# Inverses of 64x64 triangular blocks: turns on VectorE, the sum in PSUM, products on 32x32 array tiles

## What was changed

Level 0 needs no separate round on VectorE any more: mask and `XT` of a chunk follow at once on its `LOW`. `X` is no longer kept by subtraction: it stands in `bank[2g+1]`, begun with a product of two unit matrices (64x512, two matmuls a chunk), and each level's `X T1` is added to it in PSUM by TensorE (`start=False`); the masks are now negative, so that sums take the place of differences. ScalarE copies `X` out of PSUM after each level. `XT` is no longer a product in levels 0 to 4: up to there `X` consists of 32x32 diagonal blocks, and VectorE turns them (`transpose`, which turns each 32x32 block by itself). All products of levels 0 to 4 are cut into four 32x32 matmuls instead of two of 64x64, for the four diagonal blocks, on four tiles of the array. Level 5 has its three products of 64x64 as before. A chunk's product is 32 matmuls of the program where it was 16; a level is 8 products where it was 12.

```diff
+        def quarters_done(n, quartered):
+
+            return 4 * min(n + 1, quartered) + 2 * max(0, n + 1 - quartered)
...
+            for lv in range(6):
+                for g in range(NT):
+                    act.wait_ge(xn_mm, quarters_done(lv * NT + g, 5 * NT))
+                    act.activation(X[g], packed(bank[2 * g + 1][:, :]), ACT.Copy).then_inc(x_sb, 1)
...
                 ins.then_inc(t1_sb, 1)
+                dve.wait_ge(t1_sb, 2 * g + 1)
+                dve.tensor_tensor(T1[g], LOW[g], all_heads("level"), ALU.mult).then_inc(t1_sb, 1)
+                dve.wait_ge(t1_sb, 2 * g + 2)
+                dve.tensor_tensor(XT[g], all_heads("eye"), T1[g], ALU.add).then_inc(xt_sb, 1)
 
             def mask_low(lv, g):
...
+                dve.wait_ge(xt_sb, (lv - 1) * NT + g + 1)
+                dve.wait_ge(t1_mm, quarters_done((lv - 1) * NT + g, 4 * NT))
+                dve.tensor_tensor(T1[g], packed(bank[2 * g][:, :]), all_heads("level", lv * HD), ALU.mult).then_inc(t1_sb, 1)
+
+            def improve_turned(lv, g):
+                if lv < 5:
+                    dve.wait_ge(x_sb, lv * NT + g + 1)
+                    dve.transpose(R(4 + g), R(g)).then_inc(xt_sb, 1)
                 else:
...
-            def improve(lv, g):
-                if lv == 0:
-                    dve.wait_ge(t1_sb, NT + g + 1)
-                    dve.tensor_tensor(XT[g], all_heads("eye"), T1[g], ALU.subtract).then_inc(xt_sb, 1)
-                else:
-                    dve.wait_ge(xn_mm, 2 * ((lv - 1) * NT + g) + 2)
-                    dve.tensor_tensor(X[g], X[g], packed(bank[2 * g][:, :]), ALU.subtract).then_inc(x_sb, 1)
...
-            def small_products(dst, left, right, signal):
+            def small_products(dst, left, right, signal, add=False, size=HD):
 
                 for h in range(NH):
-                    for half in range(2):
-                        ps = slice(HD * half, HD * half + HD)
-                        ins = mm(dst[ps, h * HD:(h + 1) * HD], left[ps, h, :], right[ps, h, :], start=True, stop=True)
+                    for i in range(P // size):
+                        at = i * size % HD
+                        ps, cs = slice(size * i, size * i + size), slice(at, at + size)
+                        ins = mm(dst[ps, h * HD + at:h * HD + at + size], left[ps, h, cs], right[ps, h, cs], start=not add, stop=True,
+                                 skip_group_check=True)
...
+            for g in range(NT):
+                pe.wait_ge(t1_sb, 2 * g + 1)
+                pe.wait_ge(inv_sb, g + 1)
+                for half in range(2):
+                    ps = slice(HD * half, HD * half + HD)
+                    mm(bank[2 * g + 1][ps, :], const("eye")[ps, :], eye[ps, :, :], start=True, stop=True, skip_group_check=True)
+                pe.wait_ge(t1_sb, 2 * g + 2)
+                small_products(bank[2 * g + 1], T1[g], eye, xn_mm, add=True, size=SG)
+            for lv in range(1, 6):
+                size = SG if lv < 5 else HD
+                for g in range(NT):
+                    pe.wait_ge(x_sb, (lv - 1) * NT + g + 1)
+                    small_products(bank[2 * g], LOW[g], X[g], t1_mm, size=size)
                 for g in range(NT):
                     n = lv * NT + g
                     pe.wait_ge(t1_sb, NT + n + 1)
...
+                    pe.wait_ge(xt_sb, n - NT + 1)
+                    small_products(bank[2 * g + 1], XT[g], T1[g], xn_mm, add=True, size=size)
+                    if lv == 5:
+                        small_products(bank[2 * g], T1[g], XT[g], xt_mm)
```

More of the change, by code:

```diff
@@ L92, in constants @@
         s = 2 ** k
-        c[:, CONST_AT["level"] + k * HD:CONST_AT["level"] + (k + 1) * HD] = ((r64 // s) % 2 == 1) & (c64 // s == r64 // s - 1)
-    c[:, CONST_AT["level"]:CONST_AT["level"] + HD] = (c64 % 2 == 1) & (r64 == c64 - 1)
+        c[:, CONST_AT["level"] + k * HD:CONST_AT["level"] + (k + 1) * HD] = -1.0 * (((r64 // s) % 2 == 1) & (c64 // s == r64 // s - 1))
+    c[:, CONST_AT["level"]:CONST_AT["level"] + HD] = -1.0 * ((c64 % 2 == 1) & (r64 == c64 - 1))
     put("eye", r64 == c64)
@@ L977, in _ @@
                 act.activation(XTF[g][HD:P, :, 0:HD], ones[HD:P, None, 0:HD].to_broadcast([HD, NH, HD]), ACT.Copy, scale=0.0)
-                act.wait_ge(t1_sb, g + 1)
+                act.wait_ge(t1_sb, 2 * g + 1)
                 for j in range(2):
@@ L1589, in _ @@
                 ins.then_inc(t1_sb, 1)
+                dve.wait_ge(t1_sb, 2 * g + 1)
+                dve.tensor_tensor(T1[g], LOW[g], all_heads("level"), ALU.mult).then_inc(t1_sb, 1)
+                dve.wait_ge(t1_sb, 2 * g + 2)
+                dve.tensor_tensor(XT[g], all_heads("eye"), T1[g], ALU.add).then_inc(xt_sb, 1)
             def mask_low(lv, g):
-                if lv == 0:
-                    dve.wait_ge(t1_sb, g + 1)
-                    src = LOW[g]
+                dve.wait_ge(xt_sb, (lv - 1) * NT + g + 1)
@@ L1595, in mask_low @@
+                dve.wait_ge(t1_mm, quarters_done((lv - 1) * NT + g, 4 * NT))
[4 more added lines that the diff above has]
+                    dve.transpose(R(4 + g), R(g)).then_inc(xt_sb, 1)
                 else:
-                    dve.wait_ge(t1_mm, 2 * ((lv - 1) * NT + g) + 2)
+                    dve.wait_ge(xt_mm, 2 * g + 2)
@@ L1597, in mask_low @@
                     src = packed(bank[2 * g][:, :])
-                dve.tensor_tensor(T1[g], src, all_heads("level", lv * HD), ALU.mult).then_inc(t1_sb, 1)
-            def improve(lv, g):
-                if lv == 0:
-                    dve.wait_ge(t1_sb, NT + g + 1)
-                    dve.tensor_tensor(XT[g], all_heads("eye"), T1[g], ALU.subtract).then_inc(xt_sb, 1)
-                else:
-                    dve.wait_ge(xn_mm, 2 * ((lv - 1) * NT + g) + 2)
-                    dve.tensor_tensor(X[g], X[g], packed(bank[2 * g][:, :]), ALU.subtract).then_inc(x_sb, 1)
@@ L1608, in improve_turned @@
[L1608 to L1615, removed]
                     for half in range(2):
                         ps = slice(half * HD, half * HD + HD)
-                        ins = dve.tensor_tensor(XTF[g][ps, :, ps], XT[g][ps, :, :], src[ps, :, :], ALU.subtract)
+                        ins = dve.tensor_tensor(XTF[g][ps, :, ps], XT[g][ps, :, :], src[ps, :, :], ALU.add)
@@ L1619, in improve_turned @@
                     ins.then_inc(xt_sb, 1)
-            for lv in range(6):
+            for lv in range(1, 6):
                 for g in range(NT):
                     mask_low(lv, g)
-                    if lv == 0:
-                        improve(0, g)
                 if lv == 5:
@@ L1628, in _ @@
                 for g in range(NT):
-                    if lv:
-                        improve(lv, g)
                     improve_turned(lv, g)
```

## The program it belongs to

```python
def step(state, inp):
    r_t, w_t, k_t, v_t, kk_t, a_t = inp
    s_kk = jnp.einsum('bhvk,bhk->bhv', state, kk_t)
    state = (state * w_t[:, :, None, :]
             - s_kk[..., None] * (kk_t * a_t)[:, :, None, :]
             + v_t[..., None] * k_t[:, :, None, :])
    return state, jnp.einsum('bhvk,bhk->bhv', state, r_t)
```

## Baseline

| | us |
|---|---|
| three runs | 2615.58, 2616.45 (median), 2621.53 |
| span of the profiled execution | 2612.8 |
| TensorE busy in the span | 2474.0 (95%) |
| VectorE busy | 1091.6 (42%) |
| stage of the inverses, line 2470 on TensorE | 295.97 to 357.9 |

### Its profile

How to read it: one execution, slowest core, us unless ns; L and a number is a source line. 1 busy time by engine, 2 the same in 40 slices (tenths; PEclk the granted TensorE clock), 3 DMA queues, 4 the chain that set the end, 5 groups by cost and what they waited for, 6 DMA issues and landing times.

```text
span 2612.8 us, 50275 instructions
## 1 busy us (share of the span) xinstructions
PE 2474.0 (95%) x20930; PEld 1466.2 (56%) x20930; DVE 1091.6 (42%) x2136; ACT 416.4 (16%) x836; POOL 203.9 (8%) x256
## 2 busy tenths in 40 slices
PE   5999998896999999999999999789999998999999
PEld 2444687743333444433333333477656767888888
DVE  5563565424333333333333333456245345555551
ACT  2411134422000000000000000011234301111100
POOL 0000000000111111111211211300000000000000
PEclk8999999887999999999999999899999999999999
DMA  7423000105999999999999998651210022222221
GB/s 273 161 102 124 2 3 1 44 24 202 409 419 421 421 422 421 421 420 422 421 420 421 421 421 369 240 156 54 91 39 33 33 97 65 71 91 65 89 67 55
DMA packets 143748, 550.53 MB, mean 211 GB/s; under 512 B 16921, under 2 KB 52837, under 8 KB 94241
## 3 DMA queue, kind: packets, MB, share of 16 engines
q1 hardware_dynamic: 127088, 515.22, 49.7%
q0 software_dynamic: 13984, 31.53, 3.4%
q10 hardware_dynamic: 2576, 2.36, 0.3%
HBM read 537.25 MB, written 16.78 MB: 212 GB/s over the span
## 4 chain that ended last, share of the span: by engine, by line
PE 91%; DVE 4%; ACT 2%; DMA 2%; issue 1%; POOL 1%; SPq 0%; POOLq 0%; DVEq 0%; ACTq 0%
PE psum L2721 25%; PE psum L2737 13%; PE psum L2310 12%; PE psum L3058 10%; PE psum L3087 5%; PE psum L2826 4%; PE psum L2470 2%; PE psum L2642 2%; PE psum L2953 2%; PE psum L2794 2%; PE psum L3028 2%; PE psum L2930 1%; DMA ring<-in_ada_w 1%; PE psum L2610 1%; PE psum L2584 1%
## 5 line engine op out<-in xcount | busy, mean ns | idle before, releaser
L2721 PE MATMUL psum<-ring,arena 128*32 128x512 f32 x6144 | 667.6, 594 | 10.0 <-DVE arena L1838 6.6
L2721 PEld LDWEIGHTS psum<-ring,arena 128*32 128x32 f32 x6144 | 196.7, 110 | 452.7 <-issue 452.0
L2737 PE MATMUL psum<-ring,arena 128*32 128x256 f32 x6144 | 338.3, 379 | 2.2 <-DVE arena L1872 2.1
L2737 PEld LDWEIGHTS psum<-ring,arena 128*32 128x32 f32 x6144 | 200.8, 110 | 146.8 <-issue 21.9
L1838 DVE STREAM_TRANSPOSE arena<-arena 128x768 f32<-128x768 f32 x33 | 32.3, 979 | 512.5 <-PE psum L2721 512.5
L2310 PE MATMUL psum<-hT,ring 128*128 128x512 f32 x496 | 227.3, 615 | 3.3 <-ACT hT L889 3.3
L819 POOL DMA_INDIRECT arena<-h_rows,small x102 | 107.7, 1056 | 1291.5 <-issue 683.0
L2310 PEld LDWEIGHTS psum<-hT,ring 128*128 128x128 f32 x496 | 96.2, 197 | 122.3 <-issue 120.5
L3058 PE MATMUL psum<-ring 128*128 128x256 f32 x704 | 159.1, 379 | 0.5 <-ACT arena L875 0.5
L1073 ACT ACTIVATE arena<-arena 128x768 f32<-128x768 f32 x32 | 27.0, 843 | 822.9 <-DVE arena L1858 822.9
L3058 PEld LDWEIGHTS psum<-ring 128*128 128x128 f32 x704 | 133.7, 190 | 19.1 <-ACT arena L875 0.9
(11 more groups left out here) (436 smaller groups left out, 2926.5 us busy)
## 6 DMA issues: line engine op xcount, KB each, us to landing
ring<-in_exp_w SPq DMA_DIRECT2D x384, 1024.0 KB, 13.6
ring<-in_w_in SPq DMA_DIRECT2D x15, 2048.0 KB, 7.8
ring<-in_ada_w SPq DMA_DIRECT2D x12, 2048.0 KB, 8.1
ring<-in_w_ffn_in SPq DMA_DIRECT2D x22, 1024.0 KB, 7.6
expert_rows<-arena POOLq DMA_DIRECT2D x128, 96.0 KB, 5.9
ring<-in_w_ffn_out SPq DMA_DIRECT2D x8, 1408.0 KB, 6.5
ring<-in_w_out SPq DMA_DIRECT2D x2, 2048.0 KB, 7.7
ring<-in_w_o SPq DMA_DIRECT2D x2, 2048.0 KB, 7.8
```

What stands on the lines that cost most here:

```text
L2721: ins = mm(bank[s][q * SG:(q + 1) * SG, :], XG[:, k, s * SG:(s + 1) * SG], w[:, q], start=(k == 0), stop=(k == KD - 1))
L2737: ins = mm(bank[3 + s // 2][q * SG:(q + 1) * SG, (s % 2) * 256:(s % 2 + 1) * 256], aT2k[:, s, k // 2, k % 2, :], w2_slot(k)[:, q * 256:(q ...
```

## Timing with the edit

The kernel now needs 0.77% more time.

The changed kernel takes 2636.62 us, the median of four runs (2631.34 to 2641.50), against 2617.93 us for the kernel before in four runs (2615.58 to 2621.53). The ratio is 1.0077, with an interval of 1.0057 to 1.0096: slower by 0.8%, or 18.7 us. 2632.5 was forecast.

What follows compares the result with a forecast made beforehand. Bound by TensorE's instruction fetch, 3.77 us a block of 256: 301.4 + 71.6 = 373.0 where 357.9 stood, +15.1, with the clock +16.1; median 2616.45 to 2632.5 us, range 2618 to 2642 (8 in 10).

Steps and rivals of the forecast that it cites:

- the sign: Levels 1 to 5: TensorE stands still 2 to 3 us in each block of 256 instructions, cause "issue".
- The price of a block: TensorE's instruction stream, when starved: at least 3.77 us per block of 256 instructions, bounds 3.47 to 3.98.
- the stop at 320.14: Kernel before, TensorE halts until 320.31 for "issue" at a block's end; read as 3.98 us a block.
- the fixed 2.57 us beside the packet: Block time outside its packet: 3.98 us less a packet of 1.41, added to the mean packet of 1.20.
- the stop at line 2839: Kernel before: after two blocks in 3.75 us TensorE halts 1.11 us; read like the other stop.
- the lower bound of 3.47: Least block time, with the 0.9 us packet; with a lead of 3.8 it gives +5.6 us (2622).
- Instruction fetch as a rival: Levels 1 to 4: fetch hidden, blocks come as fast as used; -14 to -23 us, 2594 to 2602; chance 0.13.
- No lead: Start of level 1: next block only just asked for, no lead taken; a whole block would be -3.8 us.
- Level 0: VectorE's saved round worth nothing, unit products take it back; level 1 begins at 301.3 to 301.8, before at 301.40.
- the rival in which the four tiles take turns: Small products run one tile after another, 30 to 60 ns a pair: +17 to +78 us; chance 0.03.
- level 5 -0.1: Level 5 keeps 768 instructions, three blocks at 3.77 us, where it filled 11.40 us before.
- clock +1.0: Level 5: stretches at a low granted clock after TensorE's bursts cost 1.0 us, from 0 to 3.4.

Runs made afterwards that it cites:

- experiment 1: The changed kernel with 64x64 products at every level, turns, PSUM sum and ScalarE copies kept: 2601.0 us, ratio 0.9940 to the kernel before.
- (6): The kernel before with only its products of levels 2 to 4 cut to 32x32: 2650.0 us, ratio 1.0129.
- experiment 4: The changed kernel with two wide 64x64 by 512-column products ahead of each LOW-X product in levels 1 to 4: 2637.46 us, ratio 1.0084 to the kernel before.
- (2): The changed kernel with each LOW-X product written twice in levels 1 to 4: 2659.03 us, ratio 1.0176 to the kernel before.
- experiment 5: The changed kernel with 32x32 products at levels 0 to 2 only, 64x64 from level 3: 2620.38 us, ratio 1.0023 to the kernel before.
- experiment 3: The changed kernel with 64x64 products everywhere plus 32 one-column products ahead of each LOW-X product in levels 1 to 4: 2630.72 us, ratio 1.0055 to the kernel before.

## Review

### Why the prediction was right

**The direction and the mechanism** are shown. Four things set the time apart from every rival: the same hand-overs without the small products lose nothing (1), the small products without the hand-overs lose as forecast (6), the clock can rise without a gain (4), and blocks added are paid for (2). The stops that were named as the sign, 2 to 3 us in each block, came out at 30.9 / 16 = 1.9, because at half the clock the loads of a block alone took 1.79 us (the row at 313.31).

**The price of a block.** Forecast 3.77 us, from the stop at 320.14 and a mean packet. Levels 1 to 4: 60.70 / 16 = 3.79, with a packet of 1.9% x 16 x 60.70 / 16 = 1.15 (1.20 forecast) and so 2.64 beside it (2.57). Experiments 2, 5 and 6 give 3.65, 3.78 and 3.78. "Usable only 1.5 to 1.6 us after its packet has ended" was 1.4 in the block read above.

The mean was right, but single blocks differ: from one stop's end to the next they took 3.44 us (313.31 to 316.75) to 4.01 (320.22 to 324.23), and a block of 3.99 (324.23 to 328.22) had a packet of only 0.9, below. So the fixed 2.57 us beside the packet is not shown.

```profile
q8 instruction: 1, 0.02, 1.4%
```

That the mean came within 0.02 is in part luck. The prediction says that both stops read alike, but the second one, at line 2839, counts otherwise. Its block begins 128 loads of 15.1 ns before the stop at 1803.40, at 1801.47, and the next one is usable at 1804.51: 3.0 us. That lies below the lower bound of 3.47, and 19 blocks at 3.04 would have cost 1.3 us and not 15.1. The forecast rested on the dearer of the two stops, and the starved levels came out near that one. Why the stop at line 2839 was cheaper stays open. That a block is asked for only when the one before it is begun rests on the times of packets, 1.1 us behind the first load of the block begun at 306.13; what the fetch waits for inside was not seen.

**Instruction fetch as a rival.** The Trainium skill ("Runtime: NRT & Kernel Launch", "Instruction fetch mechanics"), by which the cost of crossing a block is mostly hidden, does not hold for these levels: the matmuls of line 2466 stood still for "issue" 30.9 us in 16 stops. Two experiments show about where hiding ends. With 46.25 / 16 = 2.9 us of work a block (experiment 4) the levels still took 60.80 us; with 3.75 (experiment 1) TensorE was busy for all of levels 1 to 5, without a stop.

**No lead.** Level 1's first stop came behind 113 of its loads (112 in the row above, one just ahead of it), less than one block after its start, as the count from the stop at 320.14 had it.

**Level 0.** Forecast to be worth nothing: from the start of the stage's first products (287.0 before, 288.0 after; the 1.0 us between them lies ahead of the change) level 1 begins after 14.4 us before and 14.9 now. So it costs 0.5. The period of a chunk on VectorE was 3.2 us (295.62 to 298.84; 3.1 forecast).

**Array and other engines.** 64 pairs of 32x32 take 0.64 us at full clock, 10 ns a pair, inside the 0.48 to 0.97 that were estimated; the rival in which the four tiles take turns, at 30 to 60 ns a pair by one tile alone, is thereby out. The Trainium skill ("TensorEngine Tiling (Array Packing)", "Gotcha 1: PSUM Pressure") says that different row tiles cannot access the same PSUM bank at once; for tiles that write different partitions this trace does not bear it out, since these four write one bank at 10 ns a pair. VectorE's turn is 0.711 us (0.71 by slope), ScalarE's copy 0.597 (0.60), and both lie hidden: ScalarE waits for TensorE 61.2 us.

**The sum.** Forecast: levels 1 to 4 +15.2 (16 x 3.77 - 45.1), level 5 -0.1, clock +1.0, together +16.1. Measured in the profiled executions: levels 1 to 4 +15.6, level 5 +1.6 (13.00 against 11.40, at a clock of 0.88), level 0 +0.5, together +17.7. The term that was too small is the clock's, and with it level 0: 1.0 was taken out of 0 to 3.4, and the half clock with which level 5 began cost about the 1.7 that the prediction gave for one such stretch. The windows show the clock full when level 1 began, at half from 309.60 to the end of level 4, and full again from 367.00.

```profile
302.90:306.10 3.20, 1.39 (x140) 1.28 (x129) 0.69 (x1) 0.60 (x1) 0.00 (x0) 1.00 0.02 5
309.60:363.60 54.00, 26.98 (x1784) 25.09 (x1784) 19.31 (x28) 8.96 (x15) 0.00 (x0) 0.50 0.02 4
363.60:367.00 3.40, 3.37 (x84) 3.30 (x85) 1.40 (x2) 0.60 (x1) 0.00 (x0) 0.55 0.02 5
367.00:376.60 9.60, 9.60 (x337) 9.60 (x333) 6.19 (x9) 2.39 (x4) 0.00 (x0) 1.00 0.03 5
```

The medians differ by 18.7. The two profiled spans differ by 23.0: 17.7 in the stage, 1.0 ahead of it and 4.3 behind it, in code that the change does not touch; the runs of one kernel lie up to 14 us apart (experiment 5). Most of the 4.3 arises in the expert layer, whose first matmul starts 18.3 us later than before (665.5, 647.2) and whose last starts 22.3 later (1678.9, 1656.6); what causes it stays open.

### What to carry to other kernels

Where matmuls are small, count the instructions before the array's time: here a stream of more than 256 instructions in 3.65 to 3.79 us, with four instructions to a matmul of fp32, was paced by its delivery and not by its work. The sign in a profile is an engine that stops for "issue" after every 128 loads while all its partners wait for it, and packets of the instruction queue at nearly even distances. Cutting a product into tiles that skip its zero blocks pays in array time only as long as the instructions that it adds still arrive in time; keeping the turns and the sum in PSUM without the cut was 0.6% faster than before.

### What the runs showed of the hardware that was not expected

A product of one column takes nearly as long as one of 32: 64 matmuls of 32x32 by one column took 0.70 us (experiment 3), as many by 32 columns 0.75 us (the row at 299.18). Four 64x64 tiles loaded with 64 columns ran at 15.1 ns a pair, four 32x32 tiles at 10, so halving the columns did not halve the time.

The granted clock was full (1.00, 2.4 GHz) when level 1 began, and TensorE was busy for 1.39 of its first 3.20 us; from 309.60 on it was half (0.50, 1.2 GHz), and it stayed there to the end of level 4, with TensorE busy for half of the time. In level 5, where TensorE was busy throughout, it was 0.55 for 3.4 us and then full. In experiment 4, with TensorE busy for three quarters of levels 1 to 4, it was 0.80 on average.
